# Eight projection products of a decode turn in one block instead of one in each of eight steps

### Which function is being tuned?

```python
def finish_layer(x, o_sb, o_dil, w_out, ln1_g, ln1_b, ...):
    mixed = jnp.concatenate([o_sb.reshape(lead + (D_SB,)), o_dil.reshape(lead + (D_DIL,))], axis=-1) @ w_out
    h1 = layer_norm(DN_ALPHA * x + mixed, ln1_g, ln1_b)
    ...                              # PEER experts of h1, second layer norm
# o_sb of the samples: stick-breaking attention over 16 cached pages of 128 positions per sequence
# o_dil of the samples: dilated-window attention over a state of 2048 positions per sequence
```

### What does the change do?

All eight products of a turn's half tile are issued one after the other at step 9, where step s from 7 to 14 had one each. The residual, which had its place at step MIX_AT + KD = 15 on VectorE, is put at step 12. The ninth turn (b = 8), which has no pages, is unchanged.

```diff
-        MIX_AT, NORM_1_AT, DEVIATION_AT, NORM_2_AT = 7, 11, 12, 13
+        MIX_AT, RESIDUAL_AT, NORM_1_AT, DEVIATION_AT, NORM_2_AT = 9, 12, 11, 12, 13
...
                         if s >= KEYS_AT and more(b):
                             turn_keys(b + 1, s - KEYS_AT)
-                        if b >= 1 and MIX_AT <= s < MIX_AT + KD:
-                            mix(b, s - MIX_AT)
+                        if b >= 1 and s == MIX_AT:
+                            for k in range(KD):
+                                mix(b, k)
...
-                    if 1 <= b < DB and s == MIX_AT + KD:
+                    if 1 <= b < DB and s == RESIDUAL_AT:
                         residual(b)
```

### Where does the old version spend its time?

How to read it: one execution, slowest core, us unless ns; L and a number is a source line. 1 busy time by engine, 2 the same in 40 slices (tenths; PEclk the granted TensorE clock), 3 DMA queues, 4 the chain that set the end, 5 groups by cost and what they waited for, 6 DMA issues and landing times.

```text
span 2255.9 us, 37365 instructions
## 1 busy us (share of the span) xinstructions
PE 2102.0 (93%) x13465; PEld 1740.7 (77%) x13465; DVE 1457.2 (65%) x3059; ACT 888.3 (39%) x1333; POOL 492.5 (22%) x533
## 2 busy tenths in 40 slices
PE   7998987889887899989997999999999999999995
PEld 7997766445543898557786889898899998898994
DVE  4162432333333577899895877877777777877777
ACT  3222845544543322335563333333333333333331
POOL 0002000212213110000002533333333333333330
PEclk9999999999998899999998999999999999999998
DMA  3334946988875994325467999989998899889981
GB/s 123 95 95 146 329 158 221 323 305 276 278 268 165 334 342 155 106 87 205 170 230 290 348 336 314 308 308 316 318 313 306 307 324 316 307 303 319 318 283 66
DMA packets 245320, 570.14 MB, mean 253 GB/s; under 512 B 31539, under 2 KB 110036, under 8 KB 243538
## 3 DMA queue, kind: packets, MB, share of 16 engines
q1 hardware_dynamic: 157042, 295.68, 38.2%
q0 software_dynamic: 88160, 272.90, 34.8%
HBM read 529.73 MB, written 105.12 MB: 281 GB/s over the span
## 4 chain that ended last, share of the span: by engine, by line
PE 81%; DVE 10%; ACT 5%; DMA 2%; issue 2%; POOL 0%; SPq 0%; ACTq 0%; DVEq 0%; POOLq 0%
PE psum L2172 22%; PE psum L2163 17%; PE psum L400 8%; PE psum L1667 5%; PE psum L1946 5%; PE psum L2153 4%; PE psum L1969 3%; PE psum L1137 2%; PE psum L1015 2%; PE psum L1053 1%; PE psum L1073 1%; PE psum L1026 1%; DVE gate_table L1895 1%; PE psum L739 1%; PE psum L1652 1%
## 5 line engine op out<-in xcount | busy, mean ns | idle before, releaser
L2172 PE MATMUL psum<-expert_parts 128*128 128x512 f32 x2304 | 548.7, 394 | 0.8 <-DVE expert_parts L2291 0.8
L2172 PEld LDWEIGHTS psum<-expert_parts 128*128 128x128 f32 x2304 | 425.6, 188 | 86.8 <-DVE expert_parts L2291 1.8
L2163 PE MATMUL psum<-h_parts,expert_parts 128*128 128x384 f32 x2304 | 444.6, 341 | 2.9 <-DVE expert_parts L2286 1.5
L2163 PEld LDWEIGHTS psum<-h_parts,expert_parts 128*128 128x128 f32 x2304 | 403.1, 189 | 10.9 <-issue 1.8
L2233 ACT ACTIVATE expert_parts<-peer 128x1024 fp32r<-128x1024 f32 x128 | 135.8, 1061 | 361.5 <-PE psum L2172 329.1
L2286 DVE TENSOR_TENSOR expert_parts<-psum,expert_parts 128x512 fp32r<-128x512 f32 x192 | 132.7, 691 | 146.1 <-ACT expert_parts L2227 146.1
L2329 DVE SCALAR_TENSOR_TENSOR kept<-experts,kept 128x1024 f32<-128x1024 f32 x160 | 204.9, 1280 | 8.4 <-DMA experts<-in_peer_v_dram,kept 3.2
L2138 POOL DMA_INDIRECT experts<-in_peer_v_dram,kept x160 | 186.1, 1163 | 70.1 <-issue 47.5
L1946 PE MATMUL psum<-h_whole,gate_table 128*128 128x384 f32 x512 | 180.4, 496 | 10.5 <-ACT gate_table L1998 10.5
L400 PE MATMUL psum<-projection_parts 128*128 128x256 f32 (+1 forms) x1440 | 174.7, 283 | 3.8 <-DVE projection_parts L506 3.8
L400 PEld LDWEIGHTS psum<-projection_parts 128*128 128x128 f32 (+1 forms) x1440 | 170.7, 175 | 6.0 <-issue 3.9
(11 more groups left out here) (286 smaller groups left out, 2925.5 us busy)
## 6 DMA issues: line engine op xcount, KB each, us to landing
peer<-in_peer_v_dram SPq DMA_DIRECT2D x128, 512.0 KB, 4.9
peer<-in_peer_u_dram SPq DMA_DIRECT2D x96, 512.0 KB, 5.3
attention<-in_cache_k_sb_dram SPq DMA_DIRECT2D x128, 256.0 KB, 5.5
sample<-in_cache_v_sb_dram POOLq DMA_DIRECT2D x128, 256.0 KB, 4.6
gates_dram<-gate_table SPq DMA_DIRECT2D x12, 2048.0 KB, 7.1
experts<-gates_dram SPq DMA_DIRECT2D x32, 768.0 KB, 6.6
out_dram<-in_state_v_win_dram POOLq DMA_DIRECT2D x20, 1022.0 KB, 23.1
kept<-in_peer_u_dram SPq DMA_DIRECT2D x32, 512.0 KB, 3.5
```

Source lines behind the costliest of these rows:

```text
L2163: last = pe.matmul(bank(6)[:, 0:ND], lhsT=u_t[s][:, a, k, :], rhs=h1_r[:, b, k, 0:ND], start=(k == 0 and n == 0), stop=(k == KD - 1 and n ...
L2172: last = pe.matmul(bank(2 * t + half), lhsT=weight[s][:, a, t * P:(t + 1) * P], rhs=v_r[s][:, b, half * 512:(half + 1) * 512], start=(firs ...
```

### How long did it take before?

| | |
|---|---|
| time, median of 3 (lowest to highest) | 2257.0 us (2256.94 to 2261.87) |
| the profiled execution | 2257.56 us, span 2255.9 us |
| granted TensorE clock, mean | 0.972 |
| busy: TensorE / its weight loads / VectorE / ScalarE / GpSimd | 93% / 77% / 65% / 39% / 22% |

### What happened to the run time?

The edit hardly moved the run time (+0.33%).

| | before | after |
|---|---|---|
| time, median of 7 | 2259.7 us (2256.94 to 2261.87) | 2267.0 us (2263.89 to 2268.64) |
| ratio, 95% interval | | 1.0033 (1.0021 to 1.0045) |
| span of the profiled execution | 2255.9 us | 2263.6 us |
| granted TensorE clock, mean | 0.972 | 0.969 |

The kernel is slower by 0.33%, 7.3 us between the medians; the interval goes from 0.21% to 0.45%.

The account below looks back on a forecast made before the run. TensorE's instruction stream was taken to bound turns 1 to 7; 6.9 us saved and 6.9 us spent per turn cancel, and 1 to 2 us of lost copy cover remain: 2258 us, range 2250 to 2268.

Parts of the forecast that it names:

- the likeliest case: Sample stage, turns 1 to 7: no net change from products, 1 to 2 us lost; 2258 us, within 0.3% at 0.56.
- What bounds the place: Steps 5 to 15 of turns 1 to 7: TensorE works without a break, so its instruction stream bounds the place.
- The sum of the products: Turns 1 to 7: eight steps each 0.86 us shorter give 6.9 us, the block takes 6.9 us back.
- The lost cover of the key copies: After step 13's key turning, little work remains to cover the 0.60 us copy: 0.1 to 0.3 us lost per turn.
- The strongest way to the other side: Steps 10 to 14 shrink 4.3 us, value pages land in 4.6 us: 1.5 us wait per turn, 2268 us; slower 0.28.

### Why was the prediction right or wrong?

The main cause is this: the block delays the freeing of four value-page slots, and the pages loaded into them come too late for the end of the turn. TensorE waits 7.9 us for value pages in turns 1 to 6 of the sample stage, where the kernel before waits nothing. With the block two steps later, so that it lies between the freeing of each slot and its next need, the waits are zero and the kernel takes 2255.4 us, 0.20% faster than the kernel before; with the block left at step 9 and only the weighing of that step moved ahead of it, 2255.9 us. With the products left spread as before and only those four loads held back, the kernel is 0.18% slower than before. With the residual alone put back to step 15 it took 2265.2 us, so the place of the residual isn't the cause.

A late start hurts only where the loads also take long. In turns 1 to 6 the last two of the four took 7.0 to 9.1 us to land. In turn 7, which loads no keys for a next sequence, they start just as late and land in 3.1 and 3.3 us, and nothing waits. That the other loads on the DMA engines make the difference fits the trace (302 GB/s moved in turn 4 and 199 GB/s in turn 7, while these pages were under way), but no run takes those loads away.

The forecast was 2258 us, practically no change, with a range of 2250 to 2268 us and 0.28 on slower by over 0.3%. The measured 2267.0 us lies in the range, near its upper end, and 0.33% is so close to 0.3% that the interval (0.21% to 0.45%) lies on both sides of it. The way to the time was another than in the likeliest case. Point by point:

- **What bounds the place: right.** In steps 5 to 15 TensorE works without a gap before the change, and the waits that the change brings in lengthen each turn directly.
- **The sum of the products: 6.9 us taken out of eight steps and 6.9 us put into one, nothing per turn. The block was right, the taking out was too small.** The block takes 6.96 us. But 0.86 us for a step that loses its product had been read at step 14 and used for all eight. At step 7 the way from the window weighing to the value weighing was 544.40 to 546.23, 1.83 us, and is 0.66 us without a product, so 1.17 us goes; at step 8 it is 1.16 us in the same way. With the waits out of the way (block at step 11) a turn, from its step 5 to the turning of its output, is 0.63 us shorter, 28.33 against 28.96 us, and the seventh 0.92 us, 4.7 us in all. The block as such is a gain.
- **The lost cover of the key copies, 0.1 to 0.3 us a turn: did not happen.** In the changed kernel TensorE stands idle in these parts for value pages and for the 0.50 us a turn that it had before, and for nothing else above 0.3 us in all of a turn; with the block at step 11 the steps behind it run without idle time.
- **The strongest way to the other side, value pages that come too late: this is what happened.** It had been put at 1.5 us in each of seven turns and 2268 us. Measured were 0.5 to 2.5 us in six turns and none in the seventh, 7.9 us. Its mechanism was right. The likeliest case has no such wait in its sum, and the only landing time that the prediction gives is 4.6 us, the median of all 128 value loads. The last two of the loads concerned took 7.0 to 9.1 us in turns 1 to 6, and the four stand in line on GpSimd 1.16 us apart, 3.5 us from the first to the last. In turn 4 page 15 has 6.2 us from its issue to its need after the change, and had 10.2 us before: 4.6 us would have fitted, the measured 7.9 us did not. The wait put at nothing, with a landing time taken from the wrong set of loads, is the step of the likeliest case that failed.

The sum as measured: the same parts of the seven turns add up to 204.8 us after the change and to 195.3 us with the block at step 11, where no page is late. So 9.5 us go to the late pages (7.9 us of it shown as idle time), the block gives 4.7 us back, and 4.8 us are lost. The medians differ by 7.3 us, the interval of the ratio goes from 4.7 to 10.2 us. What the profiles show beyond 4.8 us lies outside the changed steps, 1.7 us of it in the ninth turn, where the mean granted clock was lower for its first products (0.74 against 1.00). One profile of each kernel can't tell whether the change brings that about: with only the four loads held back, 3.6 us were lost ahead of the first place that this edit touches. This part is open.

### What carries over to other kernels?

Work that fills gaps on one engine also sets when buffers come free: before bunching it, write down for each buffer when it is freed and when its next contents are wanted, and put the block between the two, not ahead of the freeing. Cost the load by the landing time of the very loads that are concerned, with the issuing engine's line in front of them, not by the median of a group that mixes early and late ones. And look what else the DMA engines carry at that moment: with equally late loads, six turns waited here and the seventh, with fewer loads beside them, did not. The Trainium skill, DMA: Bandwidth & Descriptors, section "Rules for kernel authors", says to issue a DMA early and to wait for it late; here a kernel that is 0.33% slower and one that is 0.20% faster differ in two steps of where a block stands, which is that rule in numbers.

### What did the runs show of the hardware?

- The same load of 256 KB took from 2.9 to 9.6 us within one group of four in the kernel before; in the groups at the end of the turns 1 to 6 the medians are 6.3 to 8.1 us, against 4.6 us over all 128, and in turn 7, which loads no keys for a next sequence, the four take 3.0 to 3.2 us.
- A block of sixteen matmul instructions of 128x512 cost 0.87 us a pair. At step 7, among small products, a pair cost 1.17 us, by what the step got shorter without it. The granted clock was 1.00 in both, so the difference isn't the clock's.
